# Rest parts of the feed-forward output weights: an adding transfer in place of a VectorE subtraction

### Which function is being tuned?

```python
def swiglu(x, w_gate, w_up, w_down):
    return (jax.nn.silu(x @ w_gate) * (x @ w_up)) @ w_down

def second_block(x, ...):
    for l in range(DEPTH):                      # DEPTH = 2
        f = swiglu(rmsnorm(x, ffn1_pre_g[l]), ffn1_w_gate[l], ffn1_w_up[l], ffn1_w_down[l])
        x = x + FFN_RESIDUAL_WEIGHT * rmsnorm(f, ffn1_post_g[l])
        ...
        f = swiglu(rmsnorm(x, ffn2_pre_g[l]), ffn2_w_gate[l], ffn2_w_up[l], ffn2_w_down[l])
        x = x + FFN_RESIDUAL_WEIGHT * rmsnorm(f, ffn2_post_g[l])
    return x
```

### What was edited?

For the four down matrices VectorE no longer makes the rest part. ScalarE writes the rounded part twice: as it is, and negated into the tile of the rest part. GpSimd then starts a transfer that reads the chunk once more from HBM and adds it onto the negated rounded part. TensorE waits for that transfer. The raw buffer counts as free when the negated copy is made. The transfers carry one of four signals in turn, and GpSimd issues all 11 of a network before the small statistics of its token tiles.

```diff
+        def lo_by_dma(key):
+            return key[0][0] == "ffn"
+
+        def lo_ready(key):
+            return lo_landed[CHUNK[key] % 4][key] if lo_by_dma(key) else w_lo_made[key]
...
-                            sp.wait_ge(*w_lo_made[before])
+                            sp.wait_ge(*(minus_hi_made if lo_by_dma(before) else w_lo_made)[before])
...
             def begin(key):
-                pe.wait_ge(*w_lo_made[key])
+                pe.wait_ge(*lo_ready(key))
                 return weights(key)
...
                         if i == 0:
-                            pe.wait_ge(*w_lo_made[s, c])
+                            pe.wait_ge(*lo_ready((s, c)))
...
                 act.activation(split_tiles(key)[0][:, 0:nk * n], raw[c % 2][:, 0:nk * n], ACT.Copy).then_inc(*w_hi_made.mark(key))
+                if lo_by_dma(key):
+                    act.activation(split_tiles(key)[1][:, 0:nk * n], raw[c % 2][:, 0:nk * n], ACT.Copy, scale=-1.0).then_inc(*minus_hi_made.mark(key))
...
             def split_lo(key):
                 c = CHUNK[key]
+                if lo_by_dma(key):
+                    return
...
+            def add_whole(key):
+
+                name, layer, _, c0, _, _ = PLAN[CHUNK[key]]
+                lo = split_tiles(key)[1][:, 0:2 * D].rearrange("p (k n) -> p k n", k=2)
+                pool.wait_ge(*minus_hi_made[key])
+                pool.dma_start(lo, A[name][layer][c0:c0 + 2 * P, :].rearrange("(k p) n -> p k n", p=P),
+                               accum_op=ALU.add).then_inc(*lo_landed[CHUNK[key] % 4].mark(key))
+
...
                     if s[0] == "ffn":
+                        for c in range(CHUNK[s, 0], CHUNK[s, 0] + FT // 2):
+                            add_whole(key_of[c])
                         for t in range(NT):
```

More of the change, by code:

```diff
@@ L277, in build @@
         stored = signal("stored", 16)
+        lo_landed = [signal(f"lo_landed_{i}", 16) for i in range(4)]
         psum_full = signal("psum_full")
+        minus_hi_made = signal("minus_hi_made")
         w_hi_made, silu_c_made, mod_row_made = signal("w_hi_made"), signal("silu_c_made"), signal("mod_row_made")
```

### Where does the old version spend its time?

One profiled execution on the slowest core, in us unless ns is written; L12 is line 12 of the kernel. 1 busy time (PEld: TensorE's weight loads), 2 busy tenths in 40 slices (PEclk: granted clock), 3 DMA queues, 4 the chain that ended last, 5 costly groups with the idle time before them and its releaser, 6 DMA issues.

```text
span 2588.5 us, 42210 instructions
## 1 busy us (share of the span) xinstructions
PE 2561.6 (99%) x17332; PEld 2222.7 (86%) x17332; DVE 1686.3 (65%) x2643; ACT 1168.9 (45%) x2015; POOL 420.5 (16%) x412
## 2 busy tenths in 40 slices
PE   9999999999999999999999999999999999999998
PEld 7788887678999888867899988999888876899987
DVE  3425653667999354567799735899344477699833
ACT  4123434643555334465455533555334456355522
POOL 0230010001332001111143100333000020133200
PEclk9999999999999999999999999999999999999999
DMA  8722140112333232211233332333323212223321
GB/s 324 290 91 97 34 123 33 34 58 82 98 111 103 98 117 67 66 50 66 82 115 100 113 114 66 115 115 98 114 82 106 63 50 82 65 91 115 114 97 67
DMA packets 183854, 252.73 MB, mean 98 GB/s; under 512 B 13040, under 2 KB 158448, under 8 KB 179184
## 3 DMA queue, kind: packets, MB, share of 16 engines
q1 hardware_dynamic: 183664, 250.04, 29.3%
HBM read 247.92 MB, written 2.10 MB: 97 GB/s over the span
## 4 chain that ended last, share of the span: by engine, by line
PE 93%; DVE 3%; ACT 2%; issue 1%; POOL 1%; DMA 0%; DVEq 0%; POOLq 0%; SPq 0%; ACTq 0%
PE psum L813 90%; PE psum L1381 1%; PE psum L1265 1%; PE psum L881 1%; DVE stats_first L2198 0%; DVE work L2191 0%; ACT w_hi L1555 0%; DVE X L2194 0%; ACT work L1603 0%; PE psum L857 0%; POOL stats_first L2918 0%; DVE w_lo L2097 0%; DVE wide L2228 0%; POOL stats L2973 0%; DVE h_lo L2130 0%
## 5 line engine op out<-in xcount | busy, mean ns | idle before, releaser
L813 PE MATMUL psum<-h_hi,w_hi 128*128 128x256 f32 (+1 forms) x1520 | 498.1, 328 | 0.4 <-DVE w_lo L2097 0.3
L813 PE MATMUL psum<-h_lo,w_hi 128*128 128x256 f32 (+1 forms) x1520 | 490.8, 323 | 0.0
L813 PE MATMUL psum<-h_hi,w_lo 128*128 128x256 f32 (+1 forms) x1520 | 490.7, 323 | 0.0
L2097 DVE TENSOR_TENSOR w_lo<-raw,w_hi 128x2048 fp32r<-128x2048 f32 (+1 forms) x99 | 223.3, 2260 | 295.0 <-ACT w_hi L1555 294.4
L813 PEld LDWEIGHTS psum<-h_hi,w_hi 128*128 128x128 f32 x1520 | 289.9, 191 | 32.8 <-issue 9.6
L813 PEld LDWEIGHTS psum<-h_hi,w_lo 128*128 128x128 f32 x1520 | 289.6, 191 | 22.6
L813 PEld LDWEIGHTS psum<-h_lo,w_hi 128*128 128x128 f32 x1520 | 289.9, 191 | 19.9 <-issue 0.5
L1555 ACT ACTIVATE w_hi<-raw 128x2048 fp32r<-128x2048 f32 (+1 forms) x100 | 188.6, 1888 | 259.5 <-PE psum L813 249.5
L813 PE MATMUL psum<-w_hi,ff_hi 128*128 128x512 f32 x576 | 225.1, 391 | 1.3 <-DVE ff_lo L2714 1.3
L813 PE MATMUL psum<-w_lo,ff_hi 128*128 128x512 f32 x576 | 224.4, 390 | 0.0
L813 PE MATMUL psum<-w_hi,ff_lo 128*128 128x512 f32 x576 | 224.3, 389 | 0.0
(11 more groups left out here) (362 smaller groups left out, 5482.1 us busy)
## 6 DMA issues: line engine op xcount, KB each, us to landing
raw<-in_ffn_w_gate SPq DMA_DIRECT2D x44, 1024.0 KB, 5.3
raw<-in_ffn_w_up SPq DMA_DIRECT2D x44, 1024.0 KB, 5.3
raw<-in_ffn_w_down SPq DMA_DIRECT2D x44, 1024.0 KB, 4.8
raw<-in_w_in SPq DMA_DIRECT2D x36, 512.0 KB, 5.0
raw<-in_l_ab_w_in SPq DMA_DIRECT2D x10, 1024.0 KB, 9.9
mod_w<-in_l_ab_w_mod SPq DMA_DIRECT2D x8, 1024.0 KB, 18.1
raw<-in_w_out SPq DMA_DIRECT2D x8, 1024.0 KB, 4.9
raw<-in_cd_w_in SPq DMA_DIRECT2D x7, 1024.0 KB, 5.7
```

Source lines behind the costliest of these rows:

```text
L813: return pe.matmul(o, lhsT, rhs, start=start, stop=stop, skip_group_check=True)
L2097: dve.tensor_tensor(lo[:, 0:nk * n], raw[c % 2][:, 0:nk * n], hi[:, 0:nk * n].bitcast(F32), ALU.subtract).then_inc(*w_lo_made.mark(key))
```

### How long did it take before?

| what | value |
|---|---|
| time, median of 3 runs (lowest to highest) | 2590.54 us (2590.36 to 2590.89) |
| span of the profiled execution | 2588.5 us |
| TensorE matmuls busy | 2561.6 us (99%) |
| VectorE busy | 1686.3 us (65%) |
| ScalarE busy | 1168.9 us (45%) |
| GpSimd busy | 420.5 us (16%) |
| rounded parts on ScalarE, line 1555 | x100, 188.6 us, 1888 ns each |
| rest parts on VectorE, line 2097 | x99, 223.3 us, 2260 ns each |
| the first network's output stage on the chain of waits | from 834.86 us, the first piece 98.19 us of matmuls |
| HBM read | 247.92 MB, 97 GB/s over the span |

### What was expected?

TensorE was taken to set the time; stalls of 8.4 us at every second chunk, 3 us at the first and 9 us in the last four sum to about 20 us a network, 80 us: 2670 us, range 2622 to 2735.

### Did it help?

New time over old: 1.0604, so slower.

The changed kernel takes 2747.35 us (median; 2743.93 to 2749.23) against 2590.72 us before in the same comparison: ratio 1.0604, 95% interval 1.0591 to 1.0616. It is slower by 156.6 us, about 39 us in each of the four feed-forward networks. The profiled execution has a span of 2745.6 us, 157.1 us more than before.

A forecast was written before the change was run, and what follows sets the result against it.

The forecast's parts named there:

- VectorE's time is worth nothing: Output stage: VectorE loses 2.3 us per chunk but is not on TensorE's path, so taking it off gains nothing.
- A chunk's rest part has 6.7 us of slack once the second copy is made: Output stage: about 4.2 us pass before the transfer is issued, leaving 6.7 us until TensorE wants the rest part.
- The adding transfer needs about 8.1 us by itself, since it reads a second megabyte: Rest-part transfer: a plain load takes 4.8 us, reading the target adds 3.3 us, which makes 8.1 us.
- The raw load beside it makes that 9.5 us: The next raw load shares the engines: 9.5 us estimated, so a 2.8 us stall at every second chunk, three a network.
- The last four chunks cost 9 us a network: Parts made back to back; extra copy and transfer delay the second, third and fourth by some 3 us each, 9 us.
- TensorE's own work stays as it is: Unwritten assumption in the output stages: the sum counted only waits, with no slower matmuls; a chunk takes 10.8 us.
- The prediction's own figure for a 12 us transfer: Whole kernel: if the adding transfer took 12 us, the time would be near 2720 us.

### Why was the prediction wrong?

It foretold a slower kernel, 2670 us, range 2622 to 2735 us; 2747.35 us were measured. The direction and the wait for the transfer were right, the sum was half of what came: 20 us a network against 39. Two steps failed: the length of the transfer beside a raw load was put too low, and the slower matmuls behind each wait were left out.

**The main cause** is that TensorE, which had worked through the output stages without a gap, now waits for a transfer that takes 11.1 us where a plain one takes 7.2 us under the same conditions. With the adding taken out and all else kept, the kernel took 2642.12 us: 105 of the 156.6 us are the adding, 72 us of them as waiting and 34 us as matmuls that ran slower behind the waits. Another 30 us are a GpSimd transfer at all in place of VectorE's 2.3 us. The other 21.6 us came with ScalarE's second copy, measured with VectorE's subtraction put back behind it (2612.53 us).

- *VectorE's time is worth nothing.* Right as far as the traces tell, as no run took that work away alone: in the kernel before, TensorE waited 0.3 us in all for VectorE's rest parts of weights, and its waits for VectorE's other results, 3.6 us the largest sum among them, did not shrink when VectorE lost 96.9 us of work.
- *A chunk's rest part has 6.7 us of slack once the second copy is made.* Right: with only the copy added, no chunk of the first seven waits more than 0.31 us, as before the change. With a plain transfer of 7.2 us in place of the adding one, TensorE waited 0.51 us ahead of the third chunk.
- *The adding transfer needs about 8.1 us by itself, since it reads a second megabyte.* Right in size: the very last one of the changed kernel, with no load beside it, landed in 8.26 us, and 8.5 us was the median when the raw loads were held back. That the reading of the target is the reason is not shown by any run here.
- *The raw load beside it makes that 9.5 us.* Mis-sized: it was 11.1 us. So in the first network TensorE waited 5.3 us ahead of the first chunk and 12.5 us in all ahead of the third, fifth and seventh, where 3 and 8.4 us were forecast. With each raw load held back until the adding transfer of the chunk before it in the same buffer had landed, the kernel was 33.3 us faster (2714.04 us).
- *The last four chunks cost 9 us a network.* Nearly right in sum, 3.4 + 6.3 = 9.7 us of idle time in the first network, but by luck, as the way was another: not every part was late by 3 us. The raw load of the chunk that comes last (number 8) took 12.1 us with adding transfers in flight, against 4.9 us with plain ones, and one wait grew to 6.3 us. The step had ScalarE make these parts back to back; already before the change it waited 2.78 us for a raw load among them (at 909.85 us).
- *TensorE's own work stays as it is.* This was not written as a step, but the sum rested on it, and it is the largest error. The same matmuls took 51.7 us more in the whole kernel, and 14 us in the first network: the chunk behind a gap of 4.2 to 5.3 us had a granted clock of 0.78 to 0.87 of full speed. Within it single matmuls followed each other in 0.43 us at first (1.2 GHz) and then in 0.23 us (2.4 GHz). With the waits filled by matmuls of zeros the third chunk ran at 1.00 again, in 10.9 us in place of 14.0 us, and the kernel's own matmuls took 33 us less.

In the first network, which lost 41.5 us, the slower matmuls are 14 us of the 21 us that the sum missed, and the mis-sized transfer nearly all of the rest: 27.5 us of gaps against 20.4 us. The prediction's own figure for a 12 us transfer, 2720 us, was too low for the same reason.

Two pages of the Trainium skill bear on this. The Trainium skill, Collectives: The Full Stack, section "The bandwidth ceiling: the fold count and why AG ≠ RS ≠ AR", says that a transfer that adds is slower because it reads two sources, which halves its rate, and not because the addition costs time. It speaks of transfers between cores; the traces here agree on the rate of a local one, though they do not show its reads: from 857.2 to 868.3 us in the changed kernel the DMA engines moved up to 413 GB/s while the raw load was in flight too, and about 200 GB/s, just as busy, once only the adding transfer was left. The time to landing grew by less than the factor of two, from 5.3 us at least for a plain transfer to some 8.3 us. The Trainium skill, TensorE: Matmul & The Clock Gate, section "HAM oscillation — how this bites in real kernels", describes a kernel whose waits for transfers let the clock fall, so that each following piece starts slow. The traces agree: the granted clock was 0.78 and 0.87 behind waits of 4.3 and 4.2 us ahead of the third and the fifth chunk, and 1.00 where these waits were filled.

### What carries over to other kernels?

Before work is moved off an engine, look how long anything waits for the results in question; here TensorE waited 0.3 us in all for VectorE's rest parts of weights. What replaces the work must be judged by its latency against the slack of the buffer that it fills: here 2.3 us of VectorE became 11.1 us of transfer in a slack of 6.7 us. Price an adding transfer by how long it takes beside the loads that will run with it, 11.1 us here where a plain one took 7.2 us, and remember that it also slows those loads. Where TensorE has run without a gap, add to every new gap of some microseconds the slower clock behind it: here it cost half as much again as the gaps themselves.

### What was not expected of the hardware?

- An adding transfer of 1 MB from HBM into SBUF took 8.3 us without a raw load beside it (8.5 us in the median where the raw loads were held back) and 11.1 us beside one plain load of the same size; a plain one issued by GpSimd took 5.3 us at least and 7.2 us beside the load.
- It works in both directions: a plain load, 4.8 us in the median before and 5.6 us in the changed kernel, took 12.1 us while two and for a moment three adding transfers were in flight. The DMA view of the changed kernel from 930.4 to 942.5 us shows the 16 engines busy throughout, most of it in GpSimd's queue (packets, MB, share of 16 engines):

```profile
q0 software_dynamic: 488, 1.93, 80.9%
q1 hardware_dynamic: 300, 1.06, 23.6%
```

- Nearly equal gaps did not cost equally: behind gaps of 4.32 and 4.22 us the chunk took 14.0 and 12.8 us, and, where the raw loads were held back, behind one of 1.43 us 11.2 us at a granted clock of 1.00. Even the same chunk behind nearly the same gap, the first one behind 5.31 and 5.25 us, took 12.75 us in the changed kernel and 13.90 us in the kernel whose later waits were filled with matmuls of zeros.
- GpSimd was held 1.20 us by the issue of an adding transfer and 0.72 us by that of a plain one.
